# Work reordered behind five waits of a two-block transformer kernel

**Profiler page.** The page is one execution under the profiler, slowest core; times in us unless marked ns, Lnnn a source line. Parts: engine busy times, 40 slices in busy tenths (PEclk is TensorE's granted clock), DMA queues, the critical chain, the costliest instruction groups (busy, mean ns, idle before and its releaser), DMA issues.

```text
span 2383.7 us, 30540 instructions
## 1 busy us (share of the span) xinstructions
PE 2306.4 (97%) x11035; PEld 1833.9 (77%) x11035; DVE 1458.0 (61%) x2166; ACT 1183.4 (50%) x1621; POOL 552.8 (23%) x230
## 2 busy tenths in 40 slices
PE   7999999999999999999999999999979999999998
PEld 5766777788787667688888888888857788888786
DVE  5367674611162576678889888888887562244332
ACT  4244342222332344377787777777754742333333
POOL 4212323544422211210000000000022344423342
PEclk9999999999989999999999999999998999999999
DMA  8211238823333111379999999999961233322231
GB/s 228 54 45 45 73 105 246 274 80 95 108 113 90 51 46 44 136 301 356 375 389 389 373 369 386 387 384 362 376 242 58 80 99 97 88 71 71 63 97 62
DMA packets 321672, 435.51 MB, mean 183 GB/s; under 512 B 15088, under 2 KB 259232, under 8 KB 321568
## 3 DMA queue, kind: packets, MB, share of 16 engines
q1 hardware_dynamic: 301932, 402.58, 48.5%
q10 hardware_dynamic: 17332, 23.17, 3.1%
q0 software_dynamic: 2304, 8.39, 0.9%
HBM read 409.97 MB, written 22.02 MB: 181 GB/s over the span
## 4 chain that ended last, share of the span: by engine, by line
PE 86%; DVE 6%; DMA 4%; ACT 2%; issue 1%; SPq 0%; ACTq 0%; DVEq 0%
PE bank L838 20%; PE bank L1275 19%; PE bank L842 10%; PE bank L1286 9%; PE bank L1454 6%; PE bank L1151 5%; DMA mod_raw<-in_w_mod_dram 2%; PE bank L1126 2%; PE bank L1187 2%; PE bank L1168 2%; DVE mod_sum L2237 1%; PE bank L1294 1%; PE bank L1034 1%; PE bank L879 1%; PE bank L883 1%
## 5 line engine op out<-in xcount | busy, mean ns | idle before, releaser
L778 POOL TENSOR_TENSOR rest<-raw,head 128x1024 fp32r<-128x1024 f32 (+1 forms) x210 | 530.0, 2529 | 1055.3 <-ACT head L1581 1023.5
L2525 DVE TENSOR_TENSOR rest_m<-raw_m,head_m 128x1408 fp32r<-128x1408 f32 (+1 forms) x405 | 576.1, 1456 | 84.5 <-ACT head_m L1651 80.0
L1651 ACT ACTIVATE head_m<-raw_m 128x1408 fp32r<-128x1408 f32 (+1 forms) x405 | 495.1, 1251 | 106.4 <-DMA raw_m<-in_moe_wu_dram 37.4
L1581 ACT ACTIVATE head<-raw 128x1024 fp32r<-128x1024 f32 (+1 forms) x210 | 226.0, 1077 | 259.6 <-PE bank L842 181.7
L838 PE MATMUL bank<-HH,head 128*128 128x512 f32 x760 | 308.4, 406 | 10.6 <-DVE Q L2301 5.6
L838 PE MATMUL bank<-HL,head 128*128 128x512 f32 x760 | 301.9, 397 | 0.0
L1275 PE MATMUL bank<-head_m,XH 128*128 128x512 f32 x720 | 277.1, 385 | 2.3 <-DVE rest_m L2525 1.6
L1275 PE MATMUL bank<-head_m,XL 128*128 128x512 f32 x720 | 270.4, 375 | 0.0
L1275 PE MATMUL bank<-rest_m,XH 128*128 128x512 f32 x720 | 270.3, 375 | 0.0
L842 PE MATMUL bank<-HH,rest 128*128 128x512 f32 x760 | 192.7, 395 | 0.0
L838 PEld LDWEIGHTS bank<-HH,head 128*128 128x128 f32 x760 | 143.8, 189 | 51.9 <-issue 13.6
(11 more groups left out here) (457 smaller groups left out, 3860.7 us busy)
## 6 DMA issues: line engine op xcount, KB each, us to landing
raw_m<-in_moe_wg_dram SPq DMA_DIRECT2D x120, 704.0 KB, 8.1
raw_m<-in_moe_wu_dram SPq DMA_DIRECT2D x120, 704.0 KB, 7.1
raw_m<-in_moe_wd_dram SPq DMA_DIRECT2D x165, 512.0 KB, 5.0
raw<-in_w_in_dram SPq DMA_DIRECT2D x110, 512.0 KB, 4.0
raw<-in_w_o_dram SPq DMA_DIRECT2D x24, 512.0 KB, 4.0
mod_raw<-in_w_mod_dram ACTq DMA_DIRECT2D x12, 1024.0 KB, 6.5
raw<-in_ffn_wg_dram SPq DMA_DIRECT2D x22, 512.0 KB, 3.8
raw<-in_ffn_wu_dram SPq DMA_DIRECT2D x22, 512.0 KB, 3.9
```

Of the source, the lines that this page charges most:

```text
L778: pool.tensor_tensor(rest[slot][:, 0:kt, :], raw[slot][:, 0:kt, :], head[slot][:, 0:kt, :], ALU.subtract).then_inc(weights_split, 1)
L1581: act.activation(head[slot][:, 0:kt, :], raw[slot][:, 0:kt, :], ACT.Copy).then_inc(head_done, 1)
L1651: act.activation(head_m[at_ % HEADS_M][:, 0:w], raw_m[at_ % RAWS][:, 0:w], ACT.Copy) \
L2525: dve.tensor_tensor(rest_m[at_ % RAWS][:, 0:w], raw_m[at_ % RAWS][:, 0:w], head_m[at_ % HEADS_M][:, 0:w], ALU.subtract).then_inc(gran_spli ...
```

**Old kernel.**

| what | value |
|---|---|
| median of three runs | 2378.3 us |
| the profiled execution's own time | 2385.51 us |
| its span | 2383.7 us |
| mean granted TensorE clock | 0.981 |
| TensorE matmuls busy (PE) | 2306.4 us, 97% |
| VectorE busy (DVE) | 1458.0 us, 61% |
| ScalarE busy (ACT) | 1183.4 us, 50% |
| GpSimd busy (POOL) | 552.8 us, 23% |
| chain that ended last | PE 86%, DVE 6%, DMA 4%, ACT 2%, issue 1% |

**Computes.**

```python
def first_block(x, ...):
    h = layer_norm(x, ln_in_g, ln_in_b)
    for l in range(2):
        m = hybrid_mixer(h, ...)      # q, k, v, compressed / selected / window attention, short conv
        h = layer_norm(ALPHA * h + m, ln1_g[l], ln1_b[l])
        f = swiglu(h, ...) if l == 0 else moe_swiglu(h, ...)   # 8 experts, top 2
        h = layer_norm(ALPHA * h + f, ln2_g[l], ln2_b[l])
    return h

def cmp_attention(q, kc, vc):         # then multiplied by its gate
    sc = einsum(q, kc) * HEAD_DIM ** -0.5
    p = softmax(where(mask, sc, NEG)) * mask
    return einsum(p, vc)

def second_block(x, c, ...):
    mod = silu(c) @ w_mod + b_mod     # shift, scale, gate
    h = rms_norm(x, g_norm) * (1 + scale) + shift
    x_rnn, z_rnn, q, k, v, z_attn, g_r, g_a = split(h @ w_in)
    y_rnn = (rg_lru(conv(x_rnn)) * silu(z_rnn)) @ w_out_rnn
    y_attn = (dilated_attention_mixture(rope(q), rope(k), v) * silu(z_attn)) @ w_out_attn
    merged = sigmoid(g_r + bg_r) * y_rnn + sigmoid(g_a + bg_a) * y_attn
    return rms_norm(x + gate * (merged @ w_o), g_final)
```

**Patch.** Five orders change. (1) The last slot's rows are copied by ScalarE ahead of the first three head copies of the second block. (2) Of the eight squared tiles, the first four are summed by TensorE one by one as they come, the last four in two pairs that VectorE adds: six sums instead of four. VectorE takes all tiles first, and GpSimd makes the rest of the third slab of the second block only when the last pair is added. (3) V is copied out of its banks by ScalarE instead of VectorE; TensorE's wait for it moves from ahead of the first scores to behind them; two constant fills of VectorE go to the start of the attention, one behind the first maxima. (4) In layer 1 the first query tile is taken ahead of the wait for the duplicated keys. (5) In the last head, two gates are taken ahead of the copy of the turned probabilities of step 30 instead of behind it, and a head copy goes behind the last step.

```diff
--- before.py
+++ after.py
@@ -193,6 +193,7 @@
 N_ALL = B2_O + KT
 STEPS2 = HEADS * ST
 FILL = 6
+N_SUMS = KT // 2 + KT // 4
 HALF_TURN = [(i + ROT // 2) % ROT for i in range(ROT)]
 
 
@@ -818,7 +819,10 @@
                                             bass.IndirectOffsetOnAxis(ap=idx[:, k * ST + t:k * ST + t + 1], axis=0)) \
                         .then_inc(y_landed[t], 16)
             pool.wait_ge(norm_T, KT)
-            run(BASE_2, N_ALL - BASE_2)
+            split(BASE_2, BASE_2 % RING, KT)
+            split(BASE_2 + 1, (BASE_2 + 1) % RING, KT)
+            pool.wait_ge(lsq_added, 3 * (KT - 1) + KT // 4)
+            run(BASE_2 + 2, N_ALL - BASE_2 - 2)
 
 
         @block.tensor
@@ -941,11 +945,16 @@
 
             def row_statistics():
                 pe.wait_ge(h_taken, 1)
-                for j in range(KT // 2):
-                    pe.wait_ge(lsq_added, 3 * (KT - 1) + j + 1)
+                for j in range(N_SUMS):
+                    if j < KT // 2:
+                        pe.wait_ge(lsq_ready, 3 * KT + j + 1)
+                        place = j
+                    else:
+                        pe.wait_ge(lsq_added, 3 * (KT - 1) + j - KT // 2 + 1)
+                        place = 2 * (j - KT // 2)
                     for t in range(ST):
-                        last = pe.matmul(bank[4][:, t:t + 1], sq_ring[2 * j % 4][:, t * P:(t + 1) * P], mean_w[:, 0:1],
-                                         start=(j == 0 and t == 0), stop=(j == KT // 2 - 1 and t == ST - 1))
+                        last = pe.matmul(bank[4][:, t:t + 1], sq_ring[place][:, t * P:(t + 1) * P], mean_w[:, 0:1],
+                                         start=(j == 0 and t == 0), stop=(j == N_SUMS - 1 and t == ST - 1))
                     last.then_inc(sq_used, 1)
                 for t in range(ST):
                     pe.wait_ge(diag_ready, 3 * ST + t + 1)
@@ -1111,7 +1120,6 @@
 
                 n0 = BASE_MIX[l] + 11
                 s0 = 8 * 4 * l
-                pe.wait_ge(vg_ready, 3 * (l + 1))
                 pe.wait_ge(cx_ready, 2 * (l + 1))
                 pe.wait_ge(dup_s, 64 * (l + 1))
 
@@ -1190,6 +1198,7 @@
                     last.then_inc(pv_done, 1)
 
                 scores(0)
+                pe.wait_ge(vg_ready, 3 * (l + 1))
                 compressed_turn(0)
                 for s in range(32):
                     if s < 31:
@@ -1595,12 +1604,12 @@
                 for i, k in enumerate(CHUNKS):
                     act.wait_ge(h_taken, max(i, 1))
                     if i >= 4:
-                        act.wait_ge(sq_used, (i - 2) // 2)
+                        act.wait_ge(sq_used, i - 3)
                     act.activation(sq_ring[i % 4], H[:, k, :], ACT.Square).then_inc(lsq_ready, 1)
 
             def root():
 
-                act.wait_ge(sq_used, KT // 2)
+                act.wait_ge(sq_used, N_SUMS)
                 act.activation(nst[:, 1, :], bank[4][:, 0:ST], ACT.Sqrt, bias=eps[:, 1:2]).then_inc(lstd_ready, 1)
 
             def norm_square(L, n1, k):
@@ -1715,9 +1724,9 @@
                                 turned(q0 + 1 + third, third, UTH[:, 4 * third:4 * third + n, :], n)
                     act.activation(bsd[:, 0:1], eps[:, 0:1], ACT.Sqrt)
                     act.wait_ge(mix_ready, 2)
+                    slot_rows(s, s % 2, g0 + last - 1)
                     for k in range(3):
                         make_head(B2_X + k)
-                    slot_rows(s, s % 2, g0 + last - 1)
 
                 for q in range(2 * ST):
                     t, b = q // 2, q % 2
@@ -1834,6 +1843,10 @@
                     x = Pcm[:, 4 * b:4 * b + 4, :, :].rearrange("p h i n -> p (h i n)")
                     act.activation(x, x, ACT.Exp).then_inc(ce_ready, 1)
                 values(1)
+                for b in range(2):
+                    act.wait_ge(vg_T, 3 * l + b + 2)
+                    act.activation(V[:, b, :, :], bank[5 + b][:, :].rearrange("p (t n) -> p t n", n=P), ACT.Copy) \
+                       .then_inc(vg_ready, 1)
 
                 n0 = BASE_MIX[l] + 11
                 s0 = 8 * 4 * l
@@ -2072,15 +2085,16 @@
                         exps(s + 1)
                     if i == 1 and not last:
                         taken_in(h + 1, 1)
-                    turned(s)
-                    if i == 0 and h >= 1:
-                        head_out(h - 1)
-                    if last and i < 3:
-                        make_head(B2_GATE[i] + 3)
                     if last and i == 2:
                         act.wait_ge(tile_done, B2_GATE[1] + 1)
                         gate_in(0)
                         gate_in(1)
+                    turned(s)
+                    if i == 0 and h >= 1:
+                        head_out(h - 1)
+                    if last and i < 2:
+                        make_head(B2_GATE[i] + 3)
+                make_head(B2_GATE[2] + 3)
                 gate_in(2)
                 head_out(HEADS - 1)
 
@@ -2286,6 +2300,13 @@
                     c = WHERE["cmp_pos"] + (2 * l + kv) * CMP_PAIRS
                     step(dve.tensor_copy(A2[:, kv, 2, 0:CMP_PAIRS], par[:, c:c + CMP_PAIRS]))
 
+                def query_taken(t):
+                    n = n0 + M_Q + t
+                    dve.wait_ge(tile_done, n + 1)
+                    take(dve.tensor_scalar(Q[:, t, :], bank[n % RING][:, :], SCALE1, None, ALU.mult), n)
+
+                if l == 1:
+                    query_taken(0)
                 dve.wait_ge(dup_c, 64 * (l + 1))
                 for kv in range(2):
                     for q in range(2):
@@ -2295,10 +2316,8 @@
                             ins.then_inc(a2_ready, 1)
                         else:
                             step(ins)
-                for t in range(4):
-                    n = n0 + M_Q + t
-                    dve.wait_ge(tile_done, n + 1)
-                    take(dve.tensor_scalar(Q[:, t, :], bank[n % RING][:, :], SCALE1, None, ALU.mult), n)
+                for t in range(l, 4):
+                    query_taken(t)
                 for g in range(GROUPS):
                     step(dve.tensor_scalar(pick[:, g * NCMP:(g + 1) * NCMP], cst[:, K_ID + 32 * g:K_ID + 32 * g + NCMP],
                                            cst[:, K_ID + 64:K_ID + 65], None, ALU.add))
@@ -2325,6 +2344,8 @@
             def attention(l):
                 n0 = BASE_MIX[l] + 11
 
+                step(dve.memset(shade[:, 0:S - P], 0.0))
+                step(dve.tensor_copy(shade[:, S - P:S], causal))
                 dve.wait_ge(cs_done, l + 1)
                 ended = cst[:, K_CMP:K_CMP + ST * NCMP].rearrange("p (i n) -> p i n", n=NCMP)
                 for b in range(2):
@@ -2346,14 +2367,6 @@
                     dve.tensor_tensor(Pcm[:, hs, :, :], Pcm[:, hs, :, :],
                                       mxc[:, hs, :].unsqueeze(3).broadcast_to((P, 4, ST, NCMP)), ALU.mult) \
                        .then_inc(cp_ready, 1)
-                for b in range(2):
-                    dve.wait_ge(vg_T, 3 * l + b + 2)
-                    dve.tensor_copy(V[:, b, :, :], bank[5 + b][:, :].rearrange("p (t n) -> p t n", n=P)) \
-                       .then_inc(vg_ready, 1)
-
-                step(dve.memset(zpad[:, 0:2], 0.0))
-                step(dve.memset(shade[:, 0:S - P], 0.0))
-                step(dve.tensor_copy(shade[:, S - P:S], causal))
                 s0 = 8 * 4 * l
 
                 def maxima(s):
@@ -2403,6 +2416,7 @@
                     dve.tensor_tensor(ML[:, t + 4, :], cy[:, :], MH[:, t + 4, :], ALU.subtract).then_inc(mixl_ready, 1)
 
                 maxima(0)
+                step(dve.memset(zpad[:, 0:2], 0.0))
                 compressed_taken(0)
                 for s in range(32):
                     t, v, i, b = s // 8, s % 8, s % 8 // 2, s % 2
@@ -2658,8 +2672,8 @@
                 offset(ST - 1)
                 def pair_added(j):
 
-                    dve.wait_ge(lsq_ready, 3 * KT + 2 * j + 2)
-                    at_ = 2 * j % 4
+                    dve.wait_ge(lsq_ready, 3 * KT + KT // 2 + 2 * j + 2)
+                    at_ = 2 * j
                     dve.tensor_tensor(sq_ring[at_], sq_ring[at_], sq_ring[at_ + 1], ALU.add).then_inc(lsq_added, 1)
 
                 for i, k in enumerate(CHUNKS):
@@ -2668,10 +2682,8 @@
                     dve.wait_ge(norm_T, i + 1)
                     dve.tensor_scalar(H[:, k, :], bank[k][:, :], col("ln2_g", KT + k), col("ln2_b", KT + k),
                                       ALU.mult, ALU.add).then_inc(h_taken, 1)
-                    if i in (3, 5):
-                        pair_added((i - 3) // 2)
-                pair_added(2)
-                pair_added(3)
+                pair_added(0)
+                pair_added(1)
 
             def ffn():
                 n0 = BASE_FFN[0]
```

**After the run.** Change in run time: -0.72%.

The changed kernel took 2363.0 us (median of four runs, 2359.54 to 2367.07), the kernel before 2378.3 us beside it (2377.86 to 2379.84). The ratio is 0.9928, with a 95% interval from 0.9913 to 0.9943. Measured again later, the whole change gave 0.9923 (0.9909 to 0.9936).

A forecast was written before the change was run, and what follows sets the result against it. TensorE, busy for 97% of the span, was taken to bound the kernel. Waits of 4.1 + 0.5 + 3.2 + 2.4 + 2.6 = 12.8 us, plus 1.5 us of clock, led to 2364.0 us, range 2359.5 to 2368.0.

The forecast's parts named there:

- TensorE bounds the kernel: Whole kernel: TensorE is busy for 97% of the span, so a new order pays only in its five waits, 21.7 us together.
- The rows of slot 15: Last slot's two `ys` copies: put ahead of three head copies, they end near 1761.8 instead of 1765.9, saving 4.1 of 5.7 us.
- The squares: Row sums ahead of the second block: starting with one square frees most of 3.3 us, two extra sums cost 3.7; 0.5 us counted.
- V copied by ScalarE: Attention, both layers: ScalarE copies V while VectorE scales the compressed scores, which no longer wait; 3.2 of 3.6 us saved.
- the query tile of layer 1 taken first: Layer 1 attention: the 2.4 us query-tile wait goes, since VectorE idles ahead of it; the first layer's 3.2 us stays.
- The gates moved into ScalarE's idle time: Last head: table load and sigmoid move into ScalarE's idle time, removing the whole 2.6 us wait; the delayed head copy is used later.
- Less half clock behind the shorter stalls: Matmuls after the stalls run at clock 0.50; shorter stalls may keep some at full clock: 1.5 us, up to 5 more possible.
- The way to a slower kernel: First sum still near 1786, extra sums cost 3.7 us, other stalls reappear at the next semaphore: 2382 us; chance of slower 0.01.

**Why the prediction was right, and where its terms were off.**

The forecast was 2364.0 us with a range of 2359.5 to 2368.0; the kernel took 2363.0 us. The main cause of the gain is this: TensorE, busy for 97% of the span, idled in five places for 21.7 us, of which 6.6 us are left, and behind some of the stalls that went it had also run at half clock. A new order, with V's copy moved to another engine and two more small sums, took the time down by 0.7% (ratio 0.9928). The clock's share was shown by a kernel that kept the old order and only gave TensorE useless matmuls during two of the stalls: it ran 4.8 us faster (ratio 0.9980, 0.9971 to 0.9989).

- **TensorE bounds the kernel, so idle time of TensorE is what a new order can win.** Right. Each part put alone into the old kernel made it faster: 3.3 us for the slot's rows, 5.0 us for the squares, 4.5 us for the gates, 6.0 us for V and the query tile, 18.8 us in all against 18.3 us for the whole on a comparable baseline (each with an interval of 2 to 3 us either way). No loss from one to the next is to be seen within that.
- **The rows of slot 15, copied ahead of three head copies: 4.1 of the 5.7 us.** The mechanism was right: the wait is 1.2 us instead of 5.7 us. The size was read off one execution. Three kernels with the old order left in had waits of 4.8, 4.3 and 3.8 us, since the head copies ahead of the rows wait for slabs to land. Alone the part measured 3.3 us (1.2 to 5.5). In the pair of profiles the stretch from the last expert matmul to the tokens' last turns shortened by 6.8 us, the wait by 4.5 us and the rest by clock; with this part alone some of that was lost again, as the last turns then ran at half clock (3.26 us instead of 1.97 us).
- **The squares, a first sum that starts early against two sums more: 0.5 us.** This was the term furthest off. It priced the two extra sums at 1.84 us each, which is a sum at half clock, 3.7 us together. But TensorE now waits 1.0 us ahead of the first sum instead of 3.3 us, the first two sums run at full clock in 0.96 us each, and the clock falls only within the next two (2.92 us for both); the last two take 1.84 us each. From the start of the first sum to the end of the last it was 9.0 us for four and is 8.1 us for six. From the turned tokens to the second block it takes 15.9 us instead of 19.1 us, 3.2 us gained; with this part alone it took 16.6 us, 2.5 us gained, and the kernel 5.0 us less (2.6 to 7.1).
- **V copied by ScalarE, 3.2 us, and the query tile of layer 1 taken first, 2.4 us.** The waits went as forecast: 3.6 us became 0.5 us, and the 2.4 us of layer 1 vanished. The stretch from V's first turn in layer 1 shortened by 3.0 us where 1.8 us was the wait at most; its mean granted clock had been 0.81 and is 1.00. In two other profiles with V's copy in its old place the stretch was at full clock already and took 7.3 us, so half of that gain hangs on the execution.
- **The gates moved into ScalarE's idle time, the whole wait of 2.6 us.** The wait lost 1.9 us, not 2.6: 0.75 us for the copy of the turned probabilities itself stays. But the stretch from the last turn to the next projection shortened by 4.5 us (13.1 to 8.65 us), because the matmuls behind the wait no longer run at half clock. With the wait left in and TensorE kept busy in it, 2.6 us of the 4.5 were won. The profile of before is again the longest: in three others with the old order the stretch took 11.9 to 12.1 us.
- **Less half clock behind the shorter stalls, 1.5 us with up to 5 more.** Right in kind; the 1.5 us were too low, the upper bound was not passed. Two stalls filled with useless work gave back 3.1 and 2.6 us against the profile of before, 1.7 and 1.4 us against the shortest stretches of the old order, and 4.8 us in the times. The Trainium skill (TensorE: Matmul & The Clock Gate, Terms) puts the penalty at the throttled time times one minus the clock ratio. Behind the gates' wait TensorE worked at a clock of 0.50 from 2244.4 to 2250.0, which by that rule is an estimate of 2.8 us; the trace has 2.6 us, so it agrees.
- **The way to a slower kernel,** the first sum still starting as late and the other stalls reappearing at the next semaphore, did not come: TensorE waits 1.0 us ahead of the first sum instead of 3.3 us.

The squares and the clock were sized too low by more than the slot's rows and the gates were too high. That the median still lies 1 us from the forecast is partly luck: the medians differ by 15.3 us, while the ratio stands for 17 us (13.6 to 20.7) and the later repeat for 18 us (15.2 to 21.7). The forecast gain of 14.3 us was near the low end of the first and below the second.

The gates' table load can be checked as well. The Trainium skill (ScalarE: Activation LUTs, What ACT_TABLE_LOAD costs) puts the table load itself at about 1283 ns; here it took 1.28 us, in both kernels. What the change did was to put it and the 1.27 us for the two gates ahead of TensorE's last turn, where ScalarE idled, instead of ahead of the copy that TensorE waits for.

**What to carry to other kernels.**

When the bounding engine is TensorE, read each of its stalls together with the granted clock behind it: 1.9 us less of a wait shortened its stretch by 3.3 to 4.5 us here. Price an instruction from a row at the clock it will have in its new place, not from the row where it stands today. And where a gain is a fifth of a per cent, take the size of a wait and of a half-clock stretch from more than one execution: the `ys` wait read 3.8 to 5.7 us in four profiles of the same order.

**What the runs showed of the hardware.**

- Thirty-two useless matmuls, 7.7 us of TensorE's time, made a kernel 4.8 us faster, since its clock then stayed at 1.00 in two places where it had fallen to 0.50.
- The half clock is not bound to a place. With the slot's rows alone moved, the matmuls with `ys` ran at full clock and the turns of the tokens behind them took 3.26 us instead of 1.97 us. A wait of 1.8 us (V, layer 1) had half clock behind it in three of five profiles of the old order and none in two; behind a wait of 2.62 us the next eight matmuls took 2.02 to 2.08 us in three profiles and 1.16 us, full clock, in a fourth, where the clock fell later. Which stretches of unchanged work run at half clock also differs from execution to execution, and with the waits for landings it is part of what spreads the kernel before over 2375.3 to 2386.1 us in 35 runs.
- What sets the place at which the clock falls within the row sums was not settled: in each of the profiles that start them early, the third and fourth sum straddle the fall (2.92 to 3.55 us for the two, against 1.92 to 2.00 us for the first two).
